# Order of the seven products of the down projection, and three smaller moves, in a two-block transformer kernel

### What is the reference?

```python
# first block (D_FF = 2816), h = rms_norm(x, norm_ffn_pre)
x = x + rms_norm(mixed @ w_out, norm_mix_post)
f = (silu(h @ w_ffn_gate) * (h @ w_ffn_up)) @ w_ffn_down
x = x + rms_norm(f, norm_ffn_post)
# second block (D_FF_2 = 4096)
h2 = _rmsnorm(x, g_ffn)
x = x + jnp.square(jax.nn.relu(h2 @ w_ff1)) @ w_ff2
out = _rmsnorm(x, g_final)
```

### Which lines change?

The product with b21 moves from sixth to second place; the tile that was put off is read after the second product (b21) and not after the fifth (t3). In block 2 the squares behind the relu move from VectorE to ScalarE, with one wait more on VectorE where `f_sum` is written again. At the start of the second feed-forward part a weight chunk is split after the second and after the fourth tile, where one was split after the fourth. The vector of the norm behind the first mixer is loaded ahead of the four loads of x.

```diff
-PRODUCTS = [("b11", 0, "u", (0, 0), 1), ("t1", 3, "l", (1, 1), 1), ("t2", 5, "u", (0, 1), -1),
-            ("b22", 6, "l", (0, 1), 1), ("t3", 4, "u", (1, 1), -1), ("b21", 1, "c", (0, 0), 1),
+PRODUCTS = [("b11", 0, "u", (0, 0), 1), ("b21", 1, "c", (0, 0), 1), ("t1", 3, "l", (1, 1), 1),
+            ("t2", 5, "u", (0, 1), -1), ("b22", 6, "l", (0, 1), 1), ("t3", 4, "u", (1, 1), -1),
             ("t4", 2, "u", (1, 0), 1)]
-LATE_AT = 4
+LATE_AT = 1
...
             if stage < 3:                                   # second_halves
                 self.bring(PACE)
-        if stage == 3:
-            self.bring(1)
+            elif f in (1, AHEAD - 1):
+                self.bring(1)
...
         self.wait_ge("mixed", KD)                           # out_begin, SyncE
+        self.gain("norm_mix_post", k.T["norm_mix_post"][0])
         for i in range(TT):
             self.load(f"load_x1_{i}", k.x1[:, i, :], self.x_rows()[:, i, :])
-        self.gain("norm_mix_post", k.T["norm_mix_post"][0])
...
         self.act(k.ft[:, f % 2, :], self.bank("tile", t)[:, :], ACT.Relu).then_inc(k.sem["lin_act"], 1)   # ff_out, ScalarE
+        self.wait_ge("lin_act", k.act_count[t])
+        self.act(k.ft[:, f % 2, :], k.ft[:, f % 2, :], ACT.Square).then_inc(k.sem["f_squared"], 1)
...
         if f % 2 == 0:                                      # f_low, VectorE
+            if f:
+                self.wait_ge("f_lo_made", f_count(layer, f - 1))
             self.tt(of[1], even[0], even[1], ALU.subtract).then_inc(k.sem["f_comb"], 1)
...
     def ff_out(self, f, t):                                 # VectorE
         k = self.k
-        s = k.ft[:, f % 2, :]
-        self.wait_ge("lin_act", k.act_count[t])
-        self.tt(s, s, s, ALU.mult).then_inc(k.sem["f_squared"], 1)
         self.wait_ge("f_squared", f + 1)
         self.f_low(2, f)
```

### What does the profiler show before the change?

The page is one execution under the profiler, slowest core; times in us unless marked ns, Lnnn a source line. Parts: engine busy times, 40 slices in busy tenths (PEclk is TensorE's granted clock), DMA queues, the critical chain, the costliest instruction groups (busy, mean ns, idle before and its releaser), DMA issues.

```text
span 1514.0 us, 18108 instructions
## 1 busy us (share of the span) xinstructions
PE 1450.9 (96%) x7094; PEld 1156.2 (76%) x7094; DVE 899.2 (59%) x1437; ACT 676.4 (45%) x1302; POOL 288.8 (19%) x172
## 2 busy tenths in 40 slices
PE   7999999999999999999999998999899799999998
PEld 6877677666678788888888877877678687878886
DVE  4445543546533656656556545687633988877894
ACT  6333332565533464333323345455754434444442
POOL 0101111110001103021212100100001445554430
PEclk9999999999999999999999999999999899999999
DMA  6332132011113512315141412321112122222311
GB/s 221 103 111 69 57 111 98 31 46 50 57 64 102 196 56 98 112 56 167 42 153 55 154 42 85 126 84 56 42 40 87 39 86 112 111 111 112 125 42 56
DMA packets 37700, 135.02 MB, mean 89 GB/s; under 512 B 4832, under 2 KB 5216, under 8 KB 37360
## 3 DMA queue, kind: packets, MB, share of 16 engines
q1 hardware_dynamic: 37616, 133.88, 25.8%
HBM read 131.76 MB, written 2.10 MB: 88 GB/s over the span
## 4 chain that ended last, share of the span: by engine, by line
PE 69%; DVE 16%; ACT 7%; DMA 3%; issue 2%; POOL 1%; SPq 0%; DVEq 0%; ACTq 0%
PE bank L1419 10%; PE bank L1421 10%; PE bank L1420 10%; DVE w_lo L2306 5%; PE bank L1471 4%; PE bank L1472 4%; PE bank L1473 4%; PE bank L1452 3%; PE bank L1454 3%; PE bank L1453 3%; DVE gain_row L2306 2%; PE bank L1502 2%; PE bank L1504 2%; PE bank L1505 2%; ACT w_hi L1824 2%
## 5 line engine op out<-in xcount | busy, mean ns | idle before, releaser
L1419 PE MATMUL bank<-h_hi,w_hi 128*128 128x512 f32 x848 | 333.0, 393 | 0.8 <-DVE cat L2800 0.8
L1420 PE MATMUL bank<-h_hi,w_lo 128*128 128x512 f32 x848 | 330.2, 389 | 0.0
L1421 PE MATMUL bank<-h_lo,w_hi 128*128 128x512 f32 x848 | 330.2, 389 | 0.0
L2306 DVE TENSOR_TENSOR w_lo<-w_raw,w_hi 128x1024 fp32r<-128x1024 f32 (+1 forms) x164 | 189.2, 1164 | 182.7 <-ACT w_hi L1824 182.4
L2846 POOL TENSOR_TENSOR w_lo<-w_raw,w_hi 128x1024 fp32r<-128x1024 f32 (+1 forms) x55 | 134.2, 2450 | 755.1 <-ACT w_hi L1824 754.9
L1824 ACT ACTIVATE w_hi<-w_raw 128x1024 fp32r<-128x1024 f32 (+2 forms) x219 | 208.6, 971 | 126.5 <-PE bank L1505 44.6
L1419 PEld LDWEIGHTS bank<-h_hi,w_hi 128*128 128x128 f32 x848 | 159.2, 188 | 38.6 <-issue 5.4
L1421 PEld LDWEIGHTS bank<-h_lo,w_hi 128*128 128x128 f32 x848 | 159.2, 188 | 33.4
L1420 PEld LDWEIGHTS bank<-h_hi,w_lo 128*128 128x128 f32 x848 | 159.3, 188 | 32.1
L1502 PE MATMUL bank<-w_hi,f_hi 128*128 128x512 f32 x308 | 123.0, 399 | 15.7 <-DVE w_lo L2306 9.1
L1504 PE MATMUL bank<-w_hi,f_lo 128*128 128x512 f32 x308 | 121.5, 395 | 0.0
(11 more groups left out here) (277 smaller groups left out, 2496.8 us busy)
## 6 DMA issues: line engine op xcount, KB each, us to landing
w_raw<-in_wstream SPq DMA_DIRECT2D x196, 512.0 KB, 3.3
acc<-in_wstream SPq DMA_DIRECT2D x28, 512.0 KB, 5.5
x<-in_x SPq DMA_DIRECT2D x8, 512.0 KB, 6.7
w_k<-in_w_k SPq DMA_DIRECT2D x1, 2048.0 KB, 8.1
w_v<-in_w_v SPq DMA_DIRECT2D x1, 2048.0 KB, 10.1
raw_more<-in_wstream SPq DMA_DIRECT2D x4, 512.0 KB, 4.9
out<-acc SPq DMA_DIRECT2D x8, 256.0 KB, 2.0
w_raw<-in_wstream SPq DMA_DIRECT2D x2, 444.0 KB, 3.7
```

The source lines that it names most:

```text
L1419: self.nc.tensor.matmul(o, hi[:, j, cols], in_hi[:, j, :], start=(j == 0), stop=False)
L1420: self.nc.tensor.matmul(o, lo[:, j, cols], in_hi[:, j, :], start=False, stop=False)
L1421: done = self.nc.tensor.matmul(o, hi[:, j, cols], in_lo[:, j, :], start=False, stop=(j == nk - 1))
L2306: return self.nc.vector.tensor_tensor(out, a, b, op)
```

### How fast was the old version?

| what | value |
|---|---|
| time, median of 3 | 1517.79 us |
| the profiled execution: its time, its span | 1515.79 us, 1514.0 us |
| PE busy | 1450.9 us (96%) |
| DVE (VectorE) busy | 899.2 us (59%) |
| ACT (ScalarE) busy | 676.4 us (45%) |
| POOL (GpSimd) busy | 288.8 us (19%) |
| PE waits, from 1120 us on: for w_lo, for x (both from DVE), for ft (from ACT) | 9.1, 2.6, 1.5 us |
| start to start of three matmuls of a product, 1192.11 to 1192.79 | 0.68 us |
| the same, 1201.32 to 1202.60 | 1.28 us |

### What was expected?

TensorE was taken to bound the kernel, so only its holes could be won: 9 + 2.5 + 1 less 9 at worst, less about 4 if ScalarE's squares keep VectorE ahead; likeliest 8.5 us won, 1509 us, range 1499 to 1520.

### Did it help?

New time over old: 1.0084, so slower.

The changed kernel takes 1529.88 us (median of 5 runs, 1526.58 to 1533.11) against 1515.56 us for the kernel before in the same comparison: a ratio of 1.0084, 95% interval 1.0066 to 1.0102, so 0.84% slower. Its profiled execution spans 1524.7 us.

What follows compares the result with a forecast made beforehand.

Steps and rivals of the forecast that it cites:

- The gain in the first group: First group of the second down projection: b21 second and an earlier split win 9 us of a 14 to 15 us hole.
- The norm's vector ahead of x: Norm's vector, which landed last before a 5.03 us stall of the chain, put first: 2 to 3 us of TensorE won.
- The put-off tile ahead of t1's add: Put-off tile's chain on VectorE stands ahead of t1's read, which b22 needs: 1 us lost on each of six groups.
- t3 and t4 side by side: t3 and t4 on one pair of banks may cost 0.2 us in each of fourteen groups, 3 us.
- The strongest way to the other side: VectorE stays behind in the second projection: b22 waits 3 us in six groups, t4 0.5 us in fourteen; 1531 us.
- Slower: The outcome that the changed kernel is slower by over 0.5%, given a chance of 0.13.
- 12.5 us to all the moves: The gains side of the sum: 9 in the first group, 2.5 for the norm's vector, 1 for the x wait.
- "1 us" for one wait: TensorE's one wait of 2.6 us for x may go too; counted as 1 us won.

### Why was the prediction wrong?

The prediction was 1509 us, 8.5 us faster; the kernel takes 1529.9 us against 1515.6, 14.3 us slower. In the two profiled executions, 10.7 us apart in span, the differences lie so: the stretch of the first residual is 4.5 us shorter, the first of the seven groups of the second down projection 5.9 us shorter, the second to the sixth group 21.3 us longer, the up tiles between them 1.3 us longer and the first down projection 0.3 us longer. The rest, 1.9 us, arose ahead of the stretch of the residual, where the diff changes nothing.

**The main cause: in the new order t4 comes right behind t3 on the same pair of banks, while VectorE is about 4 us behind with adding t3's tiles.** TensorE waited at t4 in five of the seven groups of the second down projection (2.4 to 3.7 us, 17.2 us in all), and once, for 4.1 us, at b22, whose banks are t1's. Products that share a pair of banks must be apart by as much time as VectorE is behind with adding them. In the old order another product stood between any two on one pair; in the new one nothing stands between t3 and t4. With the old order and the old place of the put-off tile back, the other three moves kept, the kernel took 1501.8 us (ratio to the kernel before 0.9898); with the new order and place alone on the kernel before it took 1542.8 us (1.0162). With t4 on another pair of banks (its share of the common sum is left out, the work is the same) and the next up tiles on a free pair, all else as changed, it took 1496.9 us (0.9882): VectorE was just as late with t3, but nobody waited for it. The old order with the put-off tile read early wasn't run.

**The gain in the first group** was put at 9 us, from holes and a slow clock worth 14 to 15 us; by its length, 32.8 us against 19.0 at the full rate, they were worth 13.7. The group went from 32.8 to 26.9 us, 5.9 us less. The waits for weights did go, 9.1 to 0.8 us, but t1's add now came late and b22 waited 4.1 us. And the gain isn't the order's: with the old order and the other three moves the group takes 26.5 us, as short, and with the new order alone 30.4 us. The chunk split sooner and the squares off VectorE are enough, and their two shares weren't taken apart.

**The norm's vector ahead of x** was put at 2 to 3 us. TensorE's wait of 2.7 us at the first residual is gone, the clock stays at 1.00 and not 0.91, and the stretch from TensorE's wait at 513.4 us before (511.6 us after) to its wait for h_lo in the first feed-forward tiles takes 51.3 us and not 55.8: 4.5 us. But one pair of executions overstates it: the kernel with the new order alone, in which the vector still came last, took 53.8 us for that stretch, while all six with the vector first took 51.3. So the move is worth 2.5 to 4.5 us, and its price was about right.

**The put-off tile ahead of t1's add, "1 us on each of six groups", is the step that failed.** The tile's chain (its combinations and low halves on VectorE) was seen to delay the add that b22 waits for, with two products of cover. The six groups and the chain of about 4 us were right. Wrong was to count the backlog only up to t1's add and to set it against two products of cover. VectorE doesn't catch up: behind the four adds that the chain held up come two weight splits, and these take 3.5 and 2.6 us and not the 1.3 that they take alone, since GpSimd works beside them. In the second group t3's first tile was done at about 1249.2 us and was added at 1253.5, and there no product covers these 4 us. The cost was 3.7 us of wait and about 2.8 us of slower matmuls behind it in each of three groups (25.5 us against 19.0), 27 us from the second to the sixth group together, where the kernel before had lost 6 us in these groups. With the chain moved behind t3 the kernel took 1519.2 us, and t4's waits fell to 0.5 to 2.7 us; with GpSimd's sums cut to a sixteenth (the rest of each sum left out), 1512.4 us, and t4's waits fell to 2.4 us, though half of that gain was in the first group. So both feed the backlog, and neither is all of it.

**t3 and t4 side by side, "0.2 us in each of fourteen groups"**, was priced as a cost of its own, with VectorE up to date. There are eleven groups, four in the first projection and seven in the second. In the first, which puts no tile off, the cost stayed as small as priced: four waits of 0.35 us at t4, where three of 0.8 us had stood at t2, and four groups of 79.8 us together against 79.6. In the second it depends on the term above. They were added as two small terms, and the backlog from one is just what the other has to pay.

**The strongest way to the other side**, 1531 us, with waits at b22 in six groups of 3 us and half a microsecond at t4, had the time about right, the engine right and the place wrong: the wait is at t4 in five groups and at b22 only in the first. "Slower" had been given 13 chances in 100. VectorE's timeline of before would have borne more. One combination took 1.40 us beside GpSimd; pairs of adds stood in it without idle time before them, which means that both tiles had been done before VectorE came to them; and two splits a few us behind that combination, beside GpSimd's sums, took twice the 1.29 us of the split before them:

```profile
1275.98 2.51 DVE L2306 TENSOR_TENSOR w_lo<-acc,w_hi 128x512 fp32r<-128x512 f32 x2
...
1279.61 2.57 DVE L2306 TENSOR_TENSOR w_lo<-acc,w_hi 128x512 fp32r<-128x512 f32 x2
```

The slow splits could so have been counted into the backlog ahead of the result.

**The squares on ScalarE and the first chunk sooner** did help: with the norm's vector they are worth 17 us together (1518.9 to 1501.8 in one comparison), where the prediction had given 12.5 us to all the moves, the order among them. With them and the old order the second to the sixth group take 19.0 us each: the 6 us that the kernel before loses there are gone, a gain that the sum had only as "1 us" for one wait.

### What carries over to other kernels?

An engine that reads results late costs nothing until someone needs the buffer that it holds; so before two steps on one accumulator are put side by side, read how far behind its reader is at that point of its queue, with all that stands ahead of it there, and not what one read takes. A move of one step in a ring of buffers moves its neighbours too: see which step then takes the buffer that has just been filled. And two changes that each cost a little when the other is absent should be priced together if one makes a backlog and the other waits for it.

### What did the runs show of the hardware?

- VectorE's subtractions slow down beside GpSimd and its adds from a bank don't. A pair of split instructions (both inputs in SBUF) takes 1.28 us alone, 2.55 us beside the sums, 3.49 us beside GpSimd's own splits, and 5.59 us beside them in the first group of the kernel with the chain moved. The adds with one input from a bank stay at 682 ns on average, before and after; two of them took 1.27 us at 1253.47, in the middle of GpSimd's sums. The Trainium skill, "SBUF — State Buffer", section "Who interferes with whom", says that a VectorE instruction with two SBUF inputs contends with a GpSimd instruction that reads SBUF, and that one with at most one such input, outside the two-port modes, doesn't; the traces agree in both halves.
- A wait of TensorE costs more than its length. After the 3.68 us wait the matmuls took 0.63 us each and not 0.39, and the stretch from 1250 to 1270 us shows a granted clock of 0.83; the group lost about 6.5 us for 3.7 us of wait. The price differs from wait to wait: with GpSimd's sums cut to 32 columns, four waits of 2.40 to 2.43 us made their groups 4.0, 4.3, 4.2 and 2.8 us longer than 19.0. Behind the second the first matmul was still fast, behind the third it was slow:

```profile
1293.24 0.50 PE L1502 MATMUL bank<-w_hi,f_hi 128*128 128x512 f32 x1 [2.42 <-DVE x L2308]
...
1338.40 0.80 PE L1502 MATMUL bank<-w_hi,f_hi 128*128 128x512 f32 x1 [2.40 <-DVE x L2308]
```
